# Layer 2's attention: scores made a second time with keys on the partitions and shifted by a row of maxima, in place of turned probabilities

### Which function is being tuned?

```python
def block_causal_attention(q, k, v, chunk_id):
    ...
    def one_block(args):
        qi, ci = args
        s = jnp.einsum('bqhd,bkhd->bhqk', qi, k, preferred_element_type=jnp.float32) * scale
        visible = ci[:, None] >= chunk_id[None, :]
        s = jnp.where(visible[None, None], s, NEG)
        p = jax.nn.softmax(s, axis=-1)
        return jnp.einsum('bhqk,bkhd->bqhd', p.astype(v.dtype), v)
```

### What does the change do?

An item now runs through the scores twice. First TensorE makes the scores with the queries on the partitions, tiles 1 to 8 of a head (the meta tokens' scores of three tiles go together in one small block), a mask is added by a product over one row, and VectorE takes the maxima. They are turned to a row by products with the identity (`pe_row`), and ScalarE copies the row to row 96 of the queries' buffer, where the keys hold ones. Then TensorE makes the scores again with 128 keys on the partitions and 400, 384 or 256 queries in the free dimension (20 such chunks a head, 160 in all), shifted by the row; on the diagonal the mask's product is added. ScalarE makes exponentials straight from PSUM to SBUF, and TensorE weighs the values with them as they are. The values have a column of ones, so the sums come out as a 65th row; ScalarE copies the raw output of a piece, small products put the sums on the partitions, VectorE inverts them, TensorE spreads them, VectorE multiplies. There are three banks in the ring instead of two, four buffers of probabilities instead of two, four of keys instead of three and three of queries instead of two. The first scores of a head are made during the chunks of the head before, chunks run two ahead of the weighing, and 91 taps of the convolution are spread over 140 of the 160 chunks.

```diff
-TILE_ORDER = (1, 2, 3, 4, 5, 6, 7, 0, 8)
-ITEMS2 = [(h, i) for h in range(H2) for i in TILE_ORDER]
+PIECES2 = [(0, 400, (0, 1, 2, 3)), (400, 384, (4, 5, 6)), (784, 256, (7, 8))]
+CHUNKS2 = [(h, p, b) for h in range(H2) for p, (_, _, tiles) in enumerate(PIECES2) for b in range(tiles[-1] + 1)]
+A_HEAD = len(CHUNKS2) // H2
...
-    BANK = {1: 0, 2: 1, 3: 2, 4: 0, 5: 2, 6: 0, 7: 2, 0: 0, 8: 1}
-    GROUPS = {2: (1, 2), 4: (3, 4), 6: (5, 6), 0: (0,), 8: (7, 8)}
+    SCORE_AT = {0: 8, 1: 4, 3: 7, 5: 3, 6: 6, 8: 2, 10: 5, 11: 1}
+    ROW_AT = {14: 0, 15: 1, 16: 2}
+    SMALL = (0, 4, 8)
+    STEPS, LAST_STEP = 91, 140
...
+        self.probs = [res[:, 400 * i:400 * i + 400] for i in range(4)]
+        self.v_t = res[:, 3672:8352].rearrange("p (n h c) -> p n h c", n=9, h=H2)
+        self.keys = [plain[:, 0, 5, :], plain[:, 0, 6, :], plain[:, 0, 7, :], plain[:, 1, 7, :]]
+        self.q_t = [plain[:, 1, 5, :], plain[:, 1, 6, :], work[:, 0:WIDE]]
...
+    def pe_ring(self, t, freed=None):
+        r = len(self.ring_freed)
+        if r >= 3:
+            t.wait_ge(*self.ring_freed[r - 3])
+        if freed is None:
+            self.copies += 1
+            freed = (self.copied, self.copies)
+        self.ring_freed.append(freed)
+        return r, 3 + r % 3
...
+    def first_col(self, i):
+        return META if i in (4, 8) else 0
+    def scores(self, i):
+        b, nk = (0 if i > 4 else 2), META + i * P - self.first_col(i)
         return self.k.ps[:, b:b + -(-nk // 512), :].rearrange("p a b -> p (a b)")[:, 0:nk]
...
+    def small_scores(self):
+        return self.k.ps[:, 2, 144:144 + 16 * len(self.SMALL)]
+    def pe_score(self, t, h, i):
+        n, q0 = self.items, self.first_key(i)
+        self.items += 1
         if n == 0:
             for m in range(9):
                 t.wait_ge(*self.k.products["v2", m].freed)
...
+            t.wait_ge(self.heads_set, 11)
         for m in range(3):
             t.wait_ge(*self.k.products["keys", h // 2, m].freed)
             t.wait_ge(*self.k.products["q2", h, m].freed)
...
+        if n >= 2:
+            t.wait_ge(self.shifted, n - 1)
+        out, q, keys, k0 = self.scores(i), self.q_t[h % 3], self.keys[h % 4], self.first_col(i)
+        nk = META + i * P - k0
+        edges = sorted({0, nk} | {e for e in (512,) if e < nk})
+        products = [(out[:, c:e], q[0:QK, q0:q0 + P], keys[0:QK, k0 + c:k0 + e], True, e < nk) for c, e in zip(edges, edges[1:])]
+        products.append((out[:, nk - 64:nk], self.mask[0:1, 0:P], self.mask[0:1, P + 64:2 * P], False, True))
+        if i == 1:
+            small = self.small_scores()
+            products += [(small[:, 16 * x:16 * x + 16], q[0:QK, self.first_key(j):self.first_key(j) + P], keys[0:QK, 0:META], True, True)
+                         for x, j in enumerate(self.SMALL)]
+        t.mm(products, self.scored)
+    def pe_row(self, t, h, p):
+        r, bank = self.pe_ring(t)
+        self.rows[h, p] = r
+        t.wait_ge(self.shifted, 8 * h + 8)
+        products, c = [], 0
+        for i in PIECES2[p][2]:
+            w = P if i else META
+            column = self.neg_max[:, h % 2, i:i + 1] if i else self.neg_max[:, h % 2, 9:10]
+            products.append((self.k.ps[0:1, bank, c:c + w], column, self.k.ident[:, 0:w], True, True))
+            c += w
+        t.mm(products, self.filled)
+    def chunk(self, c):
+        h, p, b = CHUNKS2[c]
+        t0, m, tiles = PIECES2[p]
+        q0 = max(t0, self.first_key(b))
+        return slice(0, P if b else META), q0, t0 + m - q0
+    def pe_chunk(self, t, c):
+        h, p, b = CHUNKS2[c]
+        rows, q0, m = self.chunk(c)
+        r, bank = self.pe_ring(t)
+        self.chunk_ring.append(r)
+        t.wait_ge(*self.ring_freed[self.rows[h, p]])
+        k0, out = self.first_key(b), self.k.ps[rows, bank, 0:m]
+        diagonal = b > 0 and b in PIECES2[p][2]
+        products = [(out, self.keys[h % 4][0:QK + 1, k0:k0 + rows.stop], self.q_t[h % 3][0:QK + 1, q0:q0 + m], True, not diagonal)]
+        if diagonal:
+            products.append((out[:, 0:P], self.mask[0:1, P:2 * P], self.mask[0:1, 0:P], False, True))
+        t.mm(products, self.filled)
+    def pe_weigh(self, t, c):
+        h, p, b = CHUNKS2[c]
+        rows, q0, m = self.chunk(c)
+        c0 = q0 - PIECES2[p][0]
+        t.wait_ge(*self.ring_freed[self.chunk_ring[c]])
+        if b == 0:
+            t.wait_ge(self.o_copied, 3 * h + p)
+        t.mm([(self.k.ps[0:65, 6, c0:c0 + m], self.v_t[rows, b, h, :], self.probs[c % 4][rows, 0:m], b == 0, b == PIECES2[p][2][-1])], self.weighed)
+    def ended(self, c):
+        if c < 0 or CHUNKS2[c][2] != PIECES2[CHUNKS2[c][1]][2][-1]:
+            return None
+        return 3 * CHUNKS2[c][0] + CHUNKS2[c][1]
+    def columns(self, u):
+        m = PIECES2[u % 3][1]
+        return [(x, min(P, m - x * P)) for x in range(-(-m // P))]
+    def pe_column(self, t, u):
+        r, bank = self.pe_ring(t, (self.inverted, u + 1))
+        self.sums_ring.append(r)
+        t.wait_ge(self.o_copied, u + 1)
+        raw = self.o_raw[u % 2]
+        t.mm([(self.k.ps[0:w, bank, x:x + 1], raw[64:65, x * P:x * P + w], self.k.ones[64:65, 0:1], True, True)
+              for x, w in self.columns(u)], self.filled)
+    def pe_spread(self, t, u):
+        r, bank = self.pe_ring(t, (self.o_out, u + 1))
+        self.spread_ring.append(r)
+        t.wait_ge(self.inverted, u + 1)
+        t.mm([(self.k.ps[0:64, bank, x * P:x * P + w], self.inverse[0:w, u % 2, x:x + 1].broadcast_to([w, 64]), self.k.ident[0:w, 0:w], True, True)
+              for x, w in self.columns(u)], self.filled)
...
-        self.pe_score(t, 0)
-        self.pe_score(t, 1)
-        for n, (h, i) in enumerate(ITEMS2):
-            if n % 9 == 0:
-                fill = self.pe_next_head(t, h + 1)
-            if n and ITEMS2[n - 1][1] in self.GROUPS:
-                self.pe_weigh(t, n - 1)
-            advance(fill, 3 if h % 2 else 2)
-            k.label(("fill", n))
-            if n + 2 < len(ITEMS2):
-                self.pe_score(t, n + 2)
-            self.pe_turn(t, n)
-            advance(branch, self.taps(n))
-            k.label(("item", n))
-        self.pe_weigh(t, len(ITEMS2) - 1)
+        fill = self.pe_queries(t, 1, 7)
+        for n, i in enumerate(self.SCORE_AT.values()):
+            self.pe_score(t, 0, i)
+            advance(fill, 2)
+            k.label(("first", n))
+        for p in range(3):
+            self.pe_row(t, 0, p)
+        self.pe_chunk(t, 0)
+        self.pe_chunk(t, 1)
+        for c in range(len(CHUNKS2)):
+            h, s = divmod(c, A_HEAD)
+            if s == 0:
+                fill = self.pe_next_head(t, h + 2)
+            if c + 2 < len(CHUNKS2):
+                self.pe_chunk(t, c + 2)
+            advance(fill, 1 - h * s % 2)
+            k.label(("fill", c))
+            if h + 1 < H2 and s in self.SCORE_AT:
+                self.pe_score(t, h + 1, self.SCORE_AT[s])
+            if h + 1 < H2 and s in self.ROW_AT:
+                self.pe_row(t, h + 1, self.ROW_AT[s])
+            advance(branch, self.taps(c))
+            if self.ended(c - 2) is not None:
+                self.pe_column(t, self.ended(c - 2))
+            if self.ended(c - 4) is not None:
+                self.pe_spread(t, self.ended(c - 4))
+            self.pe_weigh(t, c)
+            k.label(("slot", c))
+        self.pe_column(t, 3 * H2 - 1)
+        self.pe_spread(t, 3 * H2 - 1)
...
+    def last_chunk(self, h):
+        return self.chunk_ring[A_HEAD * h + A_HEAD - 1] + 1
+    def act_row(self, a, h, p):
+        r, (t0, m, _) = self.rows[h, p], PIECES2[p]
+        a.wait_ge(self.filled, r + 1)
+        a.copy(self.q_t[h % 3][QK:QK + 1, t0:t0 + m], self.k.ps[0:1, 3 + r % 3, 0:m], inc=self.copied)
+    def act_exp(self, a, c):
+        r, (rows, _, m) = self.chunk_ring[c], self.chunk(c)
+        a.wait_ge(self.filled, r + 1)
+        a.wait_ge(self.weighed, c - 3)
+        a.act(self.probs[c % 4][rows, 0:m], self.k.ps[rows, 3 + r % 3, 0:m], ACT.Exp, inc=self.copied)
+    def act_head_copy(self, a, c):
+        u = self.ended(c)
+        m = PIECES2[u % 3][1]
+        a.wait_ge(self.weighed, c + 1)
+        a.wait_ge(self.o_out, u - 1)
+        a.copy(self.o_raw[u % 2][0:65, 0:m], self.k.ps[0:65, 6, 0:m], inc=self.o_copied)
...
+            v.tt(to[:, 4:9:4], to[:, 4:9:4], to[:, 10:12], ALU.min, inc=self.shifted)
+    def dve_inverse(self, v, u):
+        r = self.sums_ring[u]
+        v.wait_ge(self.filled, r + 1)
+        if u >= 2:
+            v.wait_ge(self.filled, self.spread_ring[u - 2] + 1)
+        whole = [x for x, w in self.columns(u) if w == P]
+        for x, w in self.columns(u):
+            if w < P:
+                v.reciprocal(self.inverse[0:w, u % 2, x:x + 1], self.k.ps[0:w, 3 + r % 3, x:x + 1])
+        v.reciprocal(self.inverse[:, u % 2, 0:len(whole)], self.k.ps[:, 3 + r % 3, 0:len(whole)], inc=self.inverted)
+    def dve_head_out(self, v, u):
```

(180 more changed lines are left out.)

29 lines of the change are left out of this document (7 added, 22 removed).

### Where does the old version spend its time?

How to read it: one execution, slowest core, us unless ns; L and a number is a source line. 1 busy time by engine, 2 the same in 40 slices (tenths; PEclk the granted TensorE clock), 3 DMA queues, 4 the chain that set the end, 5 groups by cost and what they waited for, 6 DMA issues and landing times.

```text
span 4044.4 us, 39843 instructions
## 1 busy us (share of the span) xinstructions
PE 3603.0 (89%) x16574; PEld 2906.4 (72%) x16574; DVE 1743.8 (43%) x1809; ACT 1133.7 (28%) x1477; POOL 1068.1 (26%) x1136
## 2 busy tenths in 40 slices
PE   8888698999999789877689999999979899999697
PEld 6555376888887488655468899889857777777576
DVE  3444544222222669555335555445463322444313
ACT  3333234111111522333433111111142423222232
POOL 3111144322232223000012344334322122111053
PEclk9898899999999889877789999999989999999699
DMA  3000031111111111000011111111121111000133
GB/s 111 21 21 21 16 113 60 47 47 49 49 47 49 64 58 42 11 6 6 0 56 40 42 47 48 45 45 48 47 78 43 47 63 47 27 29 24 48 121 108
DMA packets 55899, 191.20 MB, mean 47 GB/s; under 512 B 6804, under 2 KB 7188, under 8 KB 55208
## 3 DMA queue, kind: packets, MB, share of 16 engines
q1 hardware_dynamic: 55720, 188.66, 13.7%
HBM read 171.78 MB, written 16.86 MB: 47 GB/s over the span
## 4 chain that ended last, share of the span: by engine, by line
PE 78%; DVE 12%; ACT 6%; issue 2%; DMA 1%; SPq 0%; DVEq 0%; ACTq 0%
PE psum L263 21%; PE psum L264 21%; PE psum L265 21%; PE psum L136 14%; DVE mix L105 2%; DVE res L96 2%; DVE work L96 2%; DVE res L105 1%; ACT L124 1%; ACT work L124 1%; PE psum L134 1%; ACT work L129 1%; ACT w_hi L129 1%; DVE work L114 1%; DVE x_lo L96 1%
## 5 line engine op out<-in xcount | busy, mean ns | idle before, releaser
L96 POOL TENSOR_TENSOR w_lo<-w_raw,w_hi 128x256 fp32r<-128x256 f32 x1132 | 1067.9, 974 | 2941.3 <-ACT w_hi L129 2941.3
L263 PE MATMUL psum<-x_hi,w_hi 128*128 128x512 f32 (+2 forms) x3472 | 1316.1, 379 | 85.3 <-DVE x_lo L96 31.9
L264 PE MATMUL psum<-x_lo,w_hi 128*128 128x512 f32 (+2 forms) x3472 | 1265.5, 364 | 0.0
L265 PE MATMUL psum<-x_hi,w_lo 128*128 128x512 f32 (+2 forms) x3472 | 1261.7, 363 | 0.0
L263 PEld LDWEIGHTS psum<-x_hi,w_hi 128*128 128x128 f32 x3472 | 664.1, 191 | 207.9 <-issue 66.1
L129 ACT CAST w_hi<-w_raw 128x1024 fp32r<-128x1024 f32 x283 | 296.7, 1049 | 1720.0 <-PE psum L265 1706.9
L264 PEld LDWEIGHTS psum<-x_lo,w_hi 128*128 128x128 f32 x3472 | 665.0, 192 | 98.0 <-issue 20.8
L265 PEld LDWEIGHTS psum<-x_hi,w_lo 128*128 128x128 f32 x3472 | 662.6, 191 | 85.8
L263 PE MATMUL psum<-h_hi,w_hi 128*128 128x512 f32 x864 | 346.1, 401 | 31.6 <-issue 10.4
L265 PE MATMUL psum<-h_hi,w_lo 128*128 128x512 f32 x864 | 343.8, 398 | 0.0
L264 PE MATMUL psum<-h_lo,w_hi 128*128 128x512 f32 x864 | 341.2, 395 | 0.0
(11 more groups left out here) (243 smaller groups left out, 3492.2 us busy)
## 6 DMA issues: line engine op xcount, KB each, us to landing
w_raw<-w_dram SPq DMA_DIRECT2D x283, 512.0 KB, 3.2
res<-spill SPq DMA_DIRECT2D x4, 1044.0 KB, 9.1
res<-x_dram SPq DMA_DIRECT2D x8, 512.0 KB, 9.3
res<-x_dram SPq DMA_DIRECT2D x4, 1024.0 KB, 8.8
spill<-res SPq DMA_DIRECT2D x1, 4096.0 KB, 12.7
spill_a<-mix SPq DMA_DIRECT2D x8, 512.0 KB, 2.6
res<-spill_a SPq DMA_DIRECT2D x4, 1024.0 KB, 8.2
x_plain<-spill SPq DMA_DIRECT2D x4, 1024.0 KB, 12.6
```

Source lines behind the costliest of these rows:

```text
L96: self.mark(self.e.tensor_tensor(out, a, b, op), inc)
L263: t.e.matmul(out, whi, xhi, start=k == 0, stop=False, skip_group_check=True)
L264: t.e.matmul(out, whi, xlo, start=False, stop=False, skip_group_check=True)
L265: ins = t.e.matmul(out, wlo, xhi, start=False, stop=last_k, skip_group_check=True)
```

### What were the times without the change?

| | before |
|---|---|
| median of 3 runs (lowest to highest) | 4049.78 us (4049.48 to 4049.98) |
| the profiled execution: its own time | 4046.16 us |
| its span in the profile | 4044.4 us |
| TensorE (PE) busy | 3603.0 us, 89% of the span |
| weight loads (PEld) busy, beside PE | 2906.4 us, 72% |
| VectorE (DVE) busy | 1743.8 us, 43% |
| ScalarE (ACT) busy | 1133.7 us, 28% |
| GpSimd (POOL) busy | 1068.1 us, 26% |
| TensorE's share of the chain that ended last | 78% |
| mean granted clock of TensorE | 0.928 of full speed |

### What happened to the run time?

Change in run time: -0.17%.

| | before | after |
|---|---|---|
| median (lowest to highest) | 4049.88 us (4048.28 to 4053.77), 12 runs | 4044.9 us (4034.51 to 4047.84), 12 runs |
| the profiled execution: its own time, its span | 4046.16 us, 4044.4 us | 4044.52 us, 4042.7 us |
| TensorE (PE) busy | 3603.0 us, 89% | 3695.7 us, 91% |
| ScalarE (ACT) busy | 1133.7 us, 28% | 1099.2 us, 27% |
| VectorE (DVE) busy | 1743.8 us, 43% | 1740.0 us, 43% |

The ratio is 0.9983, with a 95% interval of 0.9975 to 0.9991: 5 us faster, where 56 us were forecast.

A forecast was written before the change was run, and what follows sets the result against it. TensorE was taken to bound layer 2's attention: need grows from 255 to 339 us, but fewer waits and a clock near 0.91 cut the stretch from 461 to 405 us, about 56 us less: 3994 us, range 3930 to 4062.

The forecast's parts named there:

- The stretch is bound by TensorE, by work, waits and clock: Layer 2's attention, 461 us: TensorE bounds it, partly by work, partly by waits and the clock that sinks with them.
- The waits for copies of turned probabilities vanish: Layer 2's attention: TensorE's largest waits, 31.1 and 29.9 us for ScalarE's copies, go because nothing is turned and copied before weighing.
- The clock rises to about 0.91, and need fills 0.92 of the time: Layer 2's attention: need was 0.55 of the stretch; at 0.92 and a clock near 0.91 it takes 405 us.
- TensorE's need after the change is 339 us: Layer 2's attention at full clock: 300 us for eight heads plus 39 us for queries and keys, up from 255 us.
- the forecast's 1.68 ns a column: TensorE at full clock: a 512-column record takes 0.43 us, and a float32 product has two records.
- A short product costs about 0.13 us a record, whatever its shape: TensorE's short products in layer 2's attention: a short record still takes about 0.13 us at full clock.
- the other side's ground in the prediction: Layer 2's attention: clock near 0.79, ScalarE and VectorE queue order costs 10%; stretch 477 us, kernel 4066 us; slower, chance 0.22.

### Why was the prediction wrong?

The prediction had the stretch of layer 2's attention fall from 461 to 405 us: TensorE's need there, the time of its instructions at full clock and without waits, would grow from 255 to 339 us, but its waits would nearly vanish and its clock rise. Below, the stretch runs from the first score to the first product of the output projection: 457.9 us before, 456.6 us after.

- **The stretch is bound by TensorE, by work, waits and clock.** Right. Cutting the first scores of the changed kernel to 16 columns took 82 us of need away and 55 us of time; TensorE's waits stayed at 18 us.
- **The waits for copies of turned probabilities vanish.** Right. The sum of TensorE's waits went from 102 to 11 us.
- **The clock rises to about 0.91, and need fills 0.92 of the time.** Right in size: 0.90, and 0.98. That waits were worth this much could be seen without the change: the kernel before with its weighing moved behind other work (and VectorE's maxima ahead of the convolution's taps) took 3966.2 us, with the clock at 0.88, 66 us of waits in place of 102, and the need as before.
- **TensorE's need after the change is 339 us.** This is the step that failed. It was 398 us; the need before was 273 and not 255. Added were 125 us and not 84. The columns were counted right: at the forecast's 1.68 ns a column and 0.16 us for each matmul of queries and keys, they alone make 303 us. Mis-sized was what a product costs beside its columns. The masks, 64 products of 128 columns and 64 of 64, each over one row, come to 30 us at the forecast's rates (0.215 and 0.26 us each) and took 45. The scores, into which the masks are added, paid as well: first and second scores took 157 us, and 145 where the same masks were 128 rows high. The 243 matmuls of queries and keys, now in threes between float32 products, were put at 39 us and took 53; before the change they had taken 44. The weighing, now one product at a time between scores, was put at 76 us and took 87; the rows of maxima and the spreading at 28 us and took 35. With the measured clock and waits, a need of 339 us would have meant a stretch of some 388 us, shorter than forecast.
- **A short product costs about 0.13 us a record, whatever its shape.** Wrong, and the dearest part of that step. The figure came from products of 96 rows that follow their like. A float32 product shows as two matmul records. The sum had a mask's record at 0.11 us (128 columns, by its columns) or 0.13 us (64 columns). The one-row masks, between products of 96 to 128 rows, took 0.20 and 0.15 us a record, and the same products made 128 rows high 0.10 us in both sizes.

The main cause of the outcome: TensorE got back 91 of its 102 us of waits and a higher clock, and spent both on 125 us of added need at full clock. The dearest single part of what it spent lies in the form of the masks. With their row set among 127 rows of zeros (tall masks), the same products with the same columns, the kernel took 3985.3 us in place of 4044.9. Its stretch fell from 456.6 to 398.7 us, 28 us of it by need and 30 by the clock, which rose from 0.90 to 0.96. So masks of one row in place of 128 cost 60 us, about the whole of the 56 us that were forecast as gain.

Of the 96 us of added need that are left with tall masks, the doubled scores are the largest part: cutting the first scores to 16 columns, without their masks, took 69 us of need away. With tall masks this cut brought 59 us more (3926.1 us); with one-row masks it brought 55 (3989.5 us). The tall masks alone brought 60 us and both together 119, so the two prices add up to within 4 us, and neither can be put down to the other.

That ScalarE or VectorE might hold the kernel back in their order of work was the other side's ground in the prediction, together with a clock that stays at 0.79. Neither came about: TensorE waited for all engines together 11 us.

What stays open: why the one-row masks pull the clock down. Shown is that they do, with everything else unchanged, and that taking them out altogether leaves it at 0.96 as well. It is shown of the masks alone: 72 other products of one row, those that put the sums on the partitions, stayed in all these kernels, also where the clock was 0.96. The price of the turning alone was not isolated either. The kernel before without turns and copies took 3985.9 us, but its clock stayed at 0.78 and 95 us of waits were left, 46.5 us of them for the inverse sums.

### What carries over to other kernels?

When a change trades waits for work on the bounding engine, count its instructions by shape and neighbours and not only by columns: here masks of one row among products of 96 to 128 rows were dearer than their columns, made the scores ahead of them dearer too, and lowered the clock. Padding them with rows of zeros was worth 60 us, twelve times the net effect of a rewritten attention. Before replacing an operation because an engine waits behind it, try to move the consumer: the old kernel with its weighing moved behind other work, and its maxima ahead of the taps, was 79 us faster than the new one as it stood, and 19 us faster than the new one with tall masks. And price a cut at the clock it leaves, not at the clock it found: with one-row masks, removing 82 us of need lowered the clock from 0.90 to 0.84, and gave 55 us; with tall masks 69 us of need gave 59, at 0.96 and 0.95.

### What did the runs show of the hardware that I had not expected?

**Half clock under a busy TensorE.** In the kernel after the change TensorE waited 1.76 us for ScalarE, and 0.2 us after the end of that wait the granted clock fell to 0.50, TensorE's lower level of 1.2 GHz. It stayed there for 27.3 us with no idle time by TensorE's records (a row of the timeline, and the busy time with columns as in the first fence):

```profile
1942.22 1.42 PE L136 MATMUL psum<-res 16*65 16x384 f32 x2 [1.76 <-ACT res L129]
```
```profile
1942.40:1969.70 27.30, 27.30 (x65) 14.27 (x65) 9.90 (x12) 5.61 (x10) 0.00 (x0) 0.50 0.00 1
```

The same wait, 1.75 to 1.77 us before the same product, stands in the other kernels with second scores, and the clock fell in each within 2.2 us of its end. It came back after 6.8 us without masks, after 10.2 us with tall masks, and after 6.8 us with tall masks and the first scores cut. With one-row masks and the first scores cut it stayed low for 17.1 us. In the whole stretch TensorE was at the lower level for 96 us with one-row masks, and for 31 us with tall masks as without any. In the same window as above, though not at the same instructions, the kernel with tall masks had the clock at 0.94 while TensorE was busy for only 23.85 us:

```profile
1942.40:1969.70 27.30, 23.85 (x98) 13.46 (x96) 14.60 (x18) 16.22 (x25) 5.75 (x4) 0.94 0.05 19
```

So the clock can't be read off busy shares and gaps alone; over the whole stretch it was 0.90 with one-row masks, 0.96 with tall ones and 0.96 with none. The Trainium skill, "TensorE: Matmul & The Clock Gate", Part 1, says that the gate's ratio is set by how busy the engine has been. The fall behind the wait agrees with that. Taken as the busy time of these records, the 27.30 us at the lower level do not; here the measurement decides.

**The price of a one-row mask.** A mask's record of 128 columns between products of 97 and 128 rows took 200 ns from its start to the next start, at full clock, and 103 ns when it was 128 rows high. The score's record right ahead of a mask paid as well: with 256 columns it took 308 ns ahead of a one-row mask and 215 ns ahead of a tall one, and the difference was 92 to 94 ns at every width. Some 18 us of need went from the masks' 256 records and some 12 us from the scores. A difference in height alone does not cost this: the tall masks' 128 rows also stand behind scores of 96 or 97. The Trainium skill, "TensorEngine Tiling (Array Packing)", section "Key Properties", says that changing the tiling mode drains TensorE. These times would fit that if a product of one row runs in another mode than the scores; no run here shows the mode or the drain itself.
